# Token mix step: keys and queries ahead of the statistics, small statistics on GpSimd, gate projections last

**Trace summary.** The page is one execution under the profiler, slowest core; times in us unless marked ns, Lnnn a source line. Parts: engine busy times, 40 slices in busy tenths (PEclk is TensorE's granted clock), DMA queues, the critical chain, the costliest instruction groups (busy, mean ns, idle before and its releaser), DMA issues.

```text
span 1039.3 us, 20126 instructions; the slowest of 8 cores (1034.2 to 1039.3 us)
## 1 busy us (share of the span) xinstructions
PE 908.8 (87%) x6000; PEld 492.3 (47%) x6000; DVE 672.1 (65%) x1060; ACT 548.2 (53%) x1222; POOL 340.8 (33%) x554
## 2 busy tenths in 40 slices
PE   1978888888888888898879699997999979999897
PEld 1644555555555555554334244443444434444343
DVE  1665777777677777767569227885268861688722
ACT  3436666666776777765666114654146540456501
POOL 4113343333333333343233104443034440244400
PEclk9987999999999999999899899998999989999999
DMA  9993243222222233259859822001130011200012
GB/s 171 173 197 119 85 100 112 86 90 99 90 87 95 96 96 97 86 101 191 160 102 194 169 81 82 9 9 42 42 124 9 6 48 40 102 30 6 6 41 101
DMA packets 33273, 92.89 MB, mean 89 GB/s; under 512 B 3600, under 2 KB 10000, under 8 KB 33168
## 3 DMA queue, kind: packets, MB, share of 16 engines
q1 hardware_dynamic: 25776, 63.81, 18.1%
q0 software_dynamic: 7392, 27.79, 16.9%
HBM read 88.72 MB, written 30.65 MB: 115 GB/s over the span
## 4 chain that ended last, share of the span: by engine, by line
PE 29%; DVE 24%; ACT 16%; issue 14%; DMA 11%; POOL 4%; ACTq 1%; DVEq 1%; POOLq 0%; SPq 0%
PE ps L1105 16%; DVE cc L1784 5%; DVE cc L1787 4%; DMA Wfo<-w_fo 4%; ACT cc L1440 4%; DMA RA_win<-w_in 3%; PE ps L800 3%; PE ps L1130 2%; PE ps L968 2%; PE ps L781 2%; DMA Sin<-ss 2%; DVE mv L1615 2%; DMA X<-x 2%; ACT sq L1265 1%; DVE mv L1611 1%
## 5 line engine op out<-in xcount | busy, mean ns | idle before, releaser
L1130 PE MATMUL ps<-h2T,RA_wfi 128*128 128x512 bf16 x1280 | 288.9, 381 | 9.7 <-DVE cc L1787 9.6
L1130 PEld LDWEIGHTS ps<-h2T,RA_wfi 128*128 128x128 bf16 x1280 | 122.2, 98 | 156.8 <-issue 20.2
L800 PE MATMUL ps<-RA_win,hT 128*128 128x512 bf16 x816 | 189.6, 384 | 0.0
L1105 PE MATMUL ps<-Wfo,actT 128*128 128x512 bf16 x704 | 161.1, 393 | 24.6 <-DVE ccS L1800 15.7
L1784 DVE SCALAR_TENSOR_TENSOR cc<-ps,convw,cc 128x511 f32<-128x511 f32 x176 | 131.1, 745 | 27.4 <-ACT carry L1445 24.9
L1787 DVE SCALAR_TENSOR_TENSOR cc<-ps,convw,cc 128x510 f32<-128x510 f32 x176 | 131.7, 748 | 18.3
L1440 ACT ACTIVATE cc<-ps,convw 128x512 f32<-128x512 f32 x176 | 133.3, 780 | 17.9 <-PE ps L1130 17.3
L749 POOL TENSOR_TENSOR actT<-cc,sgl 128x512 bf16<-128x512 f32 x88 | 103.0, 1170 | 80.2 <-DVE cc L1787 69.7
L1105 PEld LDWEIGHTS ps<-Wfo,actT 128*128 128x128 bf16 x704 | 70.9, 101 | 113.8 <-issue 36.5
L1411 ACT ACTIVATE sgl<-cc 128x512 bf16<-128x512 f32 x88 | 55.4, 630 | 127.2 <-POOL cc L730 103.9
L800 PEld LDWEIGHTS ps<-RA_win,hT 128*128 128x128 bf16 x816 | 78.2, 99 | 84.3 <-issue 4.5
(11 more groups left out here) (173 smaller groups left out, 1399.5 us busy)
## 6 DMA issues: line engine op xcount, KB each, us to landing
X<-x SPq DMA_DIRECT2D x18, 512.0 KB, 3.8
x1s<-X SPq DMA_DIRECT2D x17, 512.0 KB, 2.7
X<-x1s SPq DMA_DIRECT2D x17, 512.0 KB, 3.2
y<-X SPq DMA_DIRECT2D x17, 512.0 KB, 2.6
RA_win<-w_in POOLq DMA_DIRECT2D x8, 1024.0 KB, 33.7
Sin<-ss SPq DMA_DIRECT2D x16, 512.0 KB, 3.7
nss<-Sin SPq DMA_DIRECT2D x16, 512.0 KB, 3.7
RA_wfi<-w_fi POOLq DMA_DIRECT2D x8, 1024.0 KB, 24.8
```

Source lines behind the costliest of these rows:

```text
L800: ins = e.matmul(bank(bk), lhsT=hT[i % 3][:, k, :], rhs=Win[:, m, k, :], start=k == 0, stop=k == 7)
L1105: return e.matmul(bank(S0 + nd % 3), lhsT=lhs, rhs=Wfo[:, c, hf * 512:(hf + 1) * 512], start=c == 0, stop=c == 21)
L1130: ins = e.matmul(bank(f % 4), lhsT=w, rhs=h2T[:, :, k, :], start=k == 0, stop=k == 7)
```

**Timings so far.**

| | value |
|---|---|
| time, median of 3 runs | 1047.95 us (1045.96 to 1090.08) |
| the profiled execution: its time, its span | 1040.8 us, 1039.3 us |
| busy share of the span: PE, DVE, ACT, POOL | 87%, 65%, 53%, 33% |
| 60 to 400 us (token mix): busy PE, DVE, ACT, POOL | 298.50, 242.85, 229.54, 117.11 us of 340 |
| granted TensorE clock, 60 to 400 us | 0.94 |
| start of the queries' product (L1541) in two successive steps | 252.76 and 279.00 us |
| mean of GpSimd's power on the statistics (L595), 17 times | 1682 ns |

**Computes.**

```python
proj = h @ w_in                                   # 1024 -> 4096
qa, fa, ia, ga, qb, kb, vb, gb = jnp.split(proj, ...)
f = lbh + (1 - lbh) * sigmoid(heads(fa))
oa, s_a = hgrn2_chunked(heads(qa), 1 - f, log(f), heads(ia), s_a)
oa = rmsnorm(oa, norm_a) * silu(heads(ga))        # per head
qr, kr = rope(heads(qb), pos), rope(heads(kb), pos) * DK_B ** -0.5
ob, s_b = retention_chunked(qr, kr, heads(vb), s_b, log_gamma)
ob = groupnorm(ob, norm_b) * silu(heads(gb))      # per head: mean and variance
x = x + concat(oa, ob) @ w_out
x = x + (silu(g) * u) @ w_ffn_out                 # u, g: causal conv of rmsnorm(x) @ w_ffn_in
```

**Patch.** VectorE makes keys and queries of tile i right after the state additions, ahead of the statistics. Of the statistics it keeps the two reductions; the operations on four or eight columns behind them (negated mean, its square, the scaling, the epsilon) are done by GpSimd ahead of its power. TensorE transposes the next hidden tile between the two v projections, and transposes the keys ahead of the gates' projections, whose order is swapped. ScalarE copies the transposed keys ahead of the gates, and normalises the readout in two halves of four heads, the first between the two gates' activations, the second at the end.

```diff
--- before.py
+++ after.py
@@ -354,6 +354,7 @@
 
         t_sc, d_scm = sem("t_sc"), sem("d_scm")
         t_o, t_u, d_S, p_S, p_Sb = sem("t_o"), sem("t_u"), sem("d_S"), sem("p_S"), sem("p_Sb")
+        d_sm = sem("d_sm")
         a_osq, d_mv, p_mv, p_nm, a_on, d_og = (sem("a_osq"), sem("d_mv"), sem("p_mv"), sem("p_nm"), sem("a_on"),
                                                sem("d_og"))
         t_og, a_ogT, t_y, d_x1 = sem("t_og"), sem("a_ogT"), sem("t_y"), sem("d_x1")
@@ -590,8 +591,23 @@
                 e.tensor_tensor(out=ktok[par(i)][:, 4:8], in0=rt[0][:, 4:8], in1=rt[1][:, 4:8], op=ALU.add).then_inc(p_rp, 1)
 
             def mvp(k):
+
                 m = mv[k % 2]
+                te = tab[:, 16:24] if k == 16 else tab[:, 8:16]
+                e.wait_ge(l_tab, 16)
+                e.wait_ge(d_sm, k + 1)
+                j = own.mark(e.tensor_scalar(out=m[:, 4:8], in0=m[:, 0:4], scalar1=-1.0 / 128, scalar2=None, op0=ALU.mult))
+                e.wait_ge(own_p, j)
+                j = own.mark(e.tensor_tensor(out=m[:, 44:48], in0=m[:, 4:8], in1=m[:, 4:8], op=ALU.mult))
+                e.wait_ge(own_p, j)
+                if k < 2 or k == 16:
+                    e.tensor_copy(out=m[:, 16:20], in_=te[:, 0:4])
+                e.tensor_tensor(out=m[:, 20:24], in0=te[:, 4:8], in1=m[:, 44:48], op=ALU.subtract)
                 e.wait_ge(d_mv, k + 1)
+                j = own.mark(e.tensor_scalar(out=m[:, 24:32], in0=m[:, 8:16], scalar1=1.0 / 128, scalar2=None, op0=ALU.mult))
+                e.wait_ge(own_p, j)
+                j = own.mark(e.tensor_tensor(out=m[:, 24:32], in0=m[:, 24:32], in1=m[:, 16:24], op=ALU.add))
+                e.wait_ge(own_p, j)
                 e.tensor_tensor(out=m[:, 32:40], in0=m[:, 24:32], in1=mhalf.broadcast_to([128, 8]), op=ALU.pow).then_inc(p_mv, 1)
                 e.wait_ge(p_mv, k + 1)
                 e.tensor_tensor(out=m[:, 40:44], in0=m[:, 4:8], in1=m[:, 36:40], op=ALU.mult).then_inc(p_nm, 1)
@@ -1052,14 +1068,14 @@
                     su(u, i)
                 Po(k)
                 Pva(i)
-                Pvb(i)
                 if i + 1 < NT:
                     T1(i + 1)
+                Pvb(i)
                 if k1 >= 0:
                     T2(k1)
+                PkT(i)
+                Pgb(i)
                 Pga(i)
-                Pgb(i)
-                PkT(i)
                 Pqk(i)
 
             def tail(c):
@@ -1230,6 +1246,8 @@
 
             def gbx(i):
                 e.wait_ge(t_gb, i + 1)
+                if i >= 3:
+                    e.wait_ge(d_og, i - 2)
                 e.activation(out=sg[gset(i)][:, 4:8, :].rearrange("p h d -> p (h d)"), in_=bank(gbbank(i)), func=AF.Silu).then_inc(a_gb, 1)
 
             def ktx(i):
@@ -1264,21 +1282,24 @@
                     e.wait_ge(d_kT, 3)
                 e.activation(out=sq[:], in_=src, func=AF.Square).then_inc(a_osq, 1)
 
-            def onx(k):
+            def onx(k, g):
+
                 m = mv[k % 2]
-                e.wait_ge(p_nm, k + 1)
-                if k >= 1:
-                    e.wait_ge(t_og, k)
-                else:
-                    e.wait_ge(d_kT, 3)
-                for h in range(8):
+                if g == 0:
+                    e.wait_ge(p_nm, k + 1)
+                    if k >= 1:
+                        e.wait_ge(t_og, k)
+                    else:
+                        e.wait_ge(d_kT, 3)
+                for h in range(4 * g, 4 * g + 4):
                     src = quarter(O0 + h // 4, h % 4) if k < 16 else oS[:, h, :]
                     if h < 4:
                         ins = e.activation(out=og[:, h, :], in_=src, func=AF.Identity, scale=m[:, 32 + h:33 + h])
                     else:
                         ins = e.activation(out=og[:, h, :], in_=src, func=AF.Identity, scale=m[:, 32 + h:33 + h],
                                            bias=m[:, 36 + h:37 + h])
-                ins.then_inc(a_on, 1)
+                if g == 1:
+                    ins.then_inc(a_on, 1)
 
             def ogTx(k):
                 e.wait_ge(t_og, k + 1)
@@ -1368,11 +1389,12 @@
                     cast(u)
                 vax(i)
                 vbx(i)
+                ktx(i)
+                gbx(i)
+                onx(k, 0)
                 gax(i)
-                gbx(i)
-                ktx(i)
                 qkx(i)
-                onx(k)
+                onx(k, 1)
 
             def tail(c):
 
@@ -1382,12 +1404,14 @@
                     osq(15)
                     sq2(14)
                 elif c == 3:
-                    onx(15)
+                    onx(15, 0)
+                    onx(15, 1)
                     xn2x(14)
                     osq(16)
                 elif c == 5:
                     ogTx(15)
-                    onx(16)
+                    onx(16, 0)
+                    onx(16, 1)
                 elif c == 6:
                     sq2(15)
                 elif c == 7:
@@ -1599,23 +1623,12 @@
             def stats(k):
 
                 m = mv[k % 2]
-                te = tab[:, 16:24] if k == 16 else tab[:, 8:16]
                 o2 = heads(bank(O1)) if k < 16 else oS[:, 4:8]
                 e.wait_ge(a_osq, k + 1)
-                if k < 2 or k == 16:
-                    e.tensor_copy(out=m[:, 16:20], in_=te[:, 0:4])
-                k_ = own.mark(e.tensor_reduce(out=m[:, 0:4], in_=o2, axis=AX.X, op=ALU.add))
-                e.wait_ge(own_d, k_)
-                k_ = own.mark(e.tensor_scalar(out=m[:, 4:8], in0=m[:, 0:4], scalar1=-1.0 / 128, scalar2=None, op0=ALU.mult))
-                e.wait_ge(own_d, k_)
-                k_ = own.mark(e.scalar_tensor_tensor(out=m[:, 44:48], in0=m[:, 4:8], scalar=-1.0, in1=m[:, 4:8], op0=ALU.mult,
-                                                     op1=ALU.mult))
-                e.wait_ge(own_d, k_)
-                e.tensor_tensor(out=m[:, 20:24], in0=m[:, 44:48], in1=te[:, 4:8], op=ALU.add)
-                k_ = own.mark(e.tensor_reduce(out=m[:, 8:16], in_=sq[:], axis=AX.X, op=ALU.add))
-                e.wait_ge(own_d, k_)
-                e.scalar_tensor_tensor(out=m[:, 24:32], in0=m[:, 8:16], scalar=1.0 / 128, in1=m[:, 16:24], op0=ALU.mult,
-                                       op1=ALU.add).then_inc(d_mv, 1)
+                if k >= 2:
+                    e.wait_ge(p_nm, k - 1)
+                e.tensor_reduce(out=m[:, 0:4], in_=o2, axis=AX.X, op=ALU.add).then_inc(d_sm, 1)
+                e.tensor_reduce(out=m[:, 8:16], in_=sq[:], axis=AX.X, op=ALU.add).then_inc(d_mv, 1)
 
             def ogx(k):
                 e.wait_ge(a_on, k + 1)
@@ -1718,15 +1731,14 @@
                 Sadd(k)
                 for u in units(i):
                     uadd(u)
+                if i > 2:
+                    kTx(i)
+                    qTx(i)
                 stats(k)
                 if i + 1 < NT:
                     hTx(i + 1)
-                if i > 2:
-                    kTx(i)
                 if k1 >= 0:
                     h2x(k1)
-                if i > 2:
-                    qTx(i)
                 for u in units(i + 1):
                     upre(u)
```

**Forecast.** TensorE was taken as nearly full, behind its wait a ring through VectorE, GpSimd and ScalarE. A gain of 1.8 us less 0.3, 1.5 to 1.6 us a step, about 22 us, gave 1025 us, range 1010 to 1045.

**Effect.** Faster: a run takes 1.4% less time than it did.

| | before | after |
|---|---|---|
| time, median | 1047.45 us | 1032.19 us (1030.11 to 1032.84, 4 runs) |
| ratio to before, 95% interval | | 0.9856 (0.9834 to 0.9878) |
| the profiled execution: its time, its span | 1040.8, 1039.3 us | 1032.84, 1031.3 us |
| busy share: PE, DVE, ACT, POOL | 87%, 65%, 53%, 33% | 88%, 62%, 53%, 35% |
| 60 to 400 us: busy PE, DVE, ACT, POOL | 298.50, 242.85, 229.54, 117.11 us | 306.25, 229.36, 236.30, 143.52 us |

The kernel is 1.4% faster, 15 us. In a few executions the cores of one die show a lower granted clock and take some per cent longer; ratios leave these out, medians do not.

What follows compares the result with a forecast made beforehand.

Steps and rivals of the forecast that it cites:

- 22 us forecast: Fourteen token-mix steps: each gains 1.8 us less 0.3 for later scalars, 1.5 to 1.6 us, about 22 us.
- Over 2% faster: Whole kernel: time falls by over 2%, chance 0.48.
- within 2%: Whole kernel: time stays within 2% of before, chance 0.44.
- the queries would be ready near the end of the state additions: VectorE: the query product that ended at 279.68 should end near 271.5, right after the additions.
- TensorE reach the key transposes unhindered: TensorE: reaches the transposes near 274; the whole 2.4 us wait goes, 34 us in all.
- the scalars of the normalisation would be ready no sooner than before: GpSimd: reaches the statistics after its key sum, at 274.69; scalars ready near 278.6, against 278.26 before.
- a step would gain 1.5 to 1.6 us: Ready scalars to next tanh: 4.3 us instead of 6.1, gain 1.8, less 0.3 for later scalars.
- TensorE keeps roughly 0.9 us of wait: TensorE, each step: roughly 0.9 us of wait remains, now before the scores.
- this very queue: ScalarE: with scalars 4 us later, half normalisation ahead of gate and copy holds up scores; steps 28.6 us, 1081 us.

**Why the prediction was right, and where it was off.**

The main cause of the measured outcome: the change takes TensorE's wait for the queries away, 34.1 us over fourteen steps, and puts a new one of 24.0 us in front of the scores, because ScalarE's in-order list has half of the readout's normalisation, whose scalars GpSimd finishes late, ahead of the gate and the q/k copy that the scores need. With that half moved behind the copy, and nothing else, the kernel took 0.9640 of before's time instead of 0.9856; with the scalars made sooner instead, by statistics ahead of the state's scaling on GpSimd, 0.9594.

- Direction and range held: 1025 us were forecast, 1010 to 1045, and 1032.19 were measured; of the 22 us forecast, 15 came. Over 2% faster, held a little likelier (0.48) than within 2% (0.44), did not come.
- That the queries would be ready near the end of the state additions, and TensorE reach the key transposes unhindered: right. The queries were a little later than said, 2.2 us behind the additions instead of 1.6, as the key product took 1.69 us instead of 0.68; nothing waited for it.
- That the scalars of the normalisation would be ready no sooner than before, since GpSimd comes to the statistics only after its key sum: right. From the sum's end to the scalars went 4.0 us in a step on core 5 (about 3.9 were reckoned). The small operations took less than reckoned, the power more: 2.10 us in every other step, where 1.68 were put.
- That a step would gain 1.5 to 1.6 us, because the loop of work that sets it (statistics, GpSimd's scalars, ScalarE's normalisation, the next tanh and scans, statistics again) gets shorter between the scalars and the tanh: near. That stretch took 3.9 us in the same step, where 4.3 were forecast and 6.1 had been before. Steps at the full clock gained 1.3 and 1.8 us, in turn (26.19 to 24.9 and 24.4). With the lower clocks in them, the fourteen steps together gave 20.7 us on core 1, 1.5 each, and 17.2 us as the median of the eight cores, 1.2 each.
- What failed first is the term "TensorE keeps roughly 0.9 us of wait". It was mis-sized: the wait before the scores was 1.8 us on the average and up to 2.3. It also came with a cost that the sum did not have. In four of the thirteen steps of core 1 between the first and the last, and in five or six on the other cores, the granted clock fell behind this wait, and each of these steps was 1.5 us longer than its like at the full clock: about 6 us in all on core 1. They are in the gain of 1.5 us a step above.
- The end of the token mix was not in the sum either. In the last step GpSimd issues the feed-forward weights' loads ahead of the statistics, ScalarE waited 4.1 us for the scalars, and with the copy behind them one of the first feed-forward products waited 3.9 us: the step went from 26.57 to 28.66 us.
- The start of the profiled execution came 3.2 us later on the same core, it seems by its transfers; variants with the same list did not show it.
- The larger miss is one of credit. The forecast drew its gain from the new order: queries early, so that the transposes, the copy and the normalisation come early. With the statistics' small operations moved to GpSimd, and the order of before kept, the kernel took 0.9702 of before's time, and the wait for the queries vanished by itself; with the new order alone and all statistics on VectorE, 0.9881. In the whole change the half of the normalisation ahead of the copy took the larger part of the gain back: with that half moved behind the copy, 3.6% were gained instead of 1.4%. The forecast had written down this very queue, but priced it only as a risk, if GpSimd were 4 us slower still; it cost time at the speed that was forecast. So the number came near in part by luck: neither the larger gain nor what took it back was seen.

What stays open: how much the order of keys and queries is worth without the split half and with all statistics on VectorE was not tried. With the statistics on GpSimd, and the normalisation whole behind the copy, the new order took steps from 23.9 to 23.6 us. Why the granted clock fell in some of the steps with such a wait, and not in the others, is not shown.

**What to carry to other kernels.**

Before an instruction is put earlier in an engine's in-order list, ask when its last operand is ready: if it is later than what stands behind it, everything behind it waits too, and so do the engines that need it. A change that bundles a move and a reordering should be run in parts, since here one part alone gave 3.0% and the bundle 1.4%. A wait taken from the busiest engine counts only once the next one in its list is known.

**What the runs showed of the hardware.**

VectorE's key product has both inputs in SBUF. In the new place it runs while GpSimd scales the state, and took 1.69 us instead of 0.68, whereas the query product behind it, with one input in PSUM, stayed at 0.68. It goes the other way too: GpSimd's power took 2.10 us in the steps in which VectorE's product of two SBUF inputs (L1677) began 0.1 us ahead of it, and 1.67 us in the others. After, core 5:

```profile
247.01 0.68 DVE L1677 TENSOR_TENSOR vblk<-vv,cbf 128x512 bf16<-128x512 bf16 x1
...
247.12 2.10 POOL L611 TENSOR_TENSOR mv<-mv,cst 128x8 f32<-128x8 f32 x1
...
264.83 1.90 POOL L617 TENSOR_TENSOR S<-S,E 128x1024 f32<-128x1024 f32 x1
...
265.60 1.69 DVE L1577 TENSOR_TENSOR qkT<-th,ff 128x512 bf16<-128x512 f32 x1
...
267.20 0.68 DVE L1565 TENSOR_TENSOR qkT<-ps,Pc 128x512 bf16<-128x512 f32 x1
```

The key product ends at 267.29, 0.56 us after GpSimd's instruction (266.73), so it looks as if it had stood still until then. The Trainium skill says so in "SBUF — State Buffer", section "Who interferes with whom": a VectorE instruction with two SBUF inputs contends with a GpSimd instruction that reads SBUF, and whichever comes first holds the other off entirely. The trace agrees: 1.69 us beside GpSimd's instruction, 0.68 without it.

The granted clock of TensorE fell in some steps of the three kernels that leave it waiting about 2 us once a step: before, the whole change, and the new order with all statistics on VectorE. In the whole change it fell, over the eight cores and without the first and last steps, in 39 of the 48 steps with a wait of 2.0 us and more, and in one of the 56 with a wait of 1.6 or 1.7. In the three variants without that wait (the small operations moved alone, the normalisation behind the copy, the statistics ahead of the state's scaling) it was 1.00 in all these steps, on every core. What a fall costs depends on where it comes: 0.7 us a step before, 1.5 after, where it strikes the scores and the products behind them, for which the loop of work that sets the step then waits. ScalarE's wait for the transposes of the readout (L972) shows it, on core 1 in a step at the full clock and in one with a fall:

```profile
253.28 0.69 ACT L1309 ACTIVATE ogT<-ps,small 128x512 bf16<-128x512 bf16 x1 [0.56 <-PE ps L972]
...
303.99 0.69 ACT L1309 ACTIVATE ogT<-ps,small 128x512 bf16<-128x512 bf16 x1 [1.99 <-PE ps L972]
```

The step with the fall, cut into a stretch ahead of the wait, the one from the scores on, and a later one:

```profile
294.50:296.90 2.40, 2.40 (x41) 2.22 (x39) 0.00 (x0) 1.23 (x5) 0.88 (x2) 1.00 0.55 224
298.89:303.20 4.31, 4.31 (x25) 2.55 (x26) 3.12 (x7) 3.02 (x9) 0.00 (x0) 0.60 0.22 44
303.68:309.00 5.32, 5.32 (x30) 2.43 (x28) 4.52 (x8) 3.88 (x9) 0.73 (x2) 1.00 0.02 3
```

The full speed is 2.4 GHz, the lower level 1.2, half of it; a mean of 0.60 of the full speed says that most of the 4.31 us behind the wait went at the lower level; ahead of the wait and afterwards it is the full one. Eight row products in that stretch took 2.90 us, eight more behind it 1.89:

```profile
300.49 2.90 PE L816 MATMUL ps<-RA_win,hT 128*128 128x512 bf16 x8
303.68 1.89 PE L816 MATMUL ps<-RA_win,hT 128*128 128x512 bf16 x8
```
